# Extra load buffers for the weight stream during the attention of a decoder layer, on eight cores

## What was changed

Three more 4 KB buffers take part before the attention ends: `compressor` (KB 100, where the compressor's second input `cmp_in1` lay) from the first `br` unit on; `turned` (KB 84, the temporaries 6 and 7), which before was the fourth of the `tmp` group; and `queries` (KB 104, where `us`, the own rows of the input, lay). `compressor` and `queries` take one unit each. Each group's first load carries its waits. The unit `hid2 0 3 1` is loaded twelve places later than its name would put it, and the starts of the other groups shift by one to three places. Some semaphores of the start are used again for the new buffers.

```diff
+LATE = U[("hid2", 0, 3, 1)]
...
-    return front[:behind] + [U[("qa", 0)]] + front[behind:] + AFTER_HIDDEN + list(range(at, UNITS))
+    behind_keys = U[("kv", "vw")] + RAW + 24
+    rest = [u for u in range(at, behind_keys + 1) if u != LATE]
+    return front[:behind] + [U[("qa", 0)]] + front[behind:] + AFTER_HIDDEN + rest + [LATE] + list(range(behind_keys + 1, UNITS))
...
-    "inputs": (U[("kv", "vw")] + RAW + 10, 10),
-    "tables": (U[("kv", "vw")] + RAW + 20, 1),
-    "keys": (U[("kv", "vw")] + RAW + 21, 1),
-    "tmp": (U[("kv", "vw")] + RAW + 26, 4),
-    "merged": (U[("kv", "vw")] + RAW + 46, 1),
+    "compressor": (U[("br", 1, 0, 0)], 1),
+    "inputs": (VW + RAW + 11, 10),
+    "tables": (VW + RAW + 21, 1),
+    "keys": (VW + RAW + 22, 1),
+    "turned": (VW + RAW + 23, 1),
+    "queries": (VW + RAW + 24, 1),
+    "tmp": (VW + RAW + 29, 3),
+    "merged": (VW + RAW + 48, 1),
 }
 MORE_AT = {
...
+    "compressor": (100,),
...
-    "tmp": (72, 76, 80, 84),
+    "turned": (84,),
+    "queries": (104,),
+    "tmp": (72, 76, 80),
     "merged": (96,),
 }
+ONCE = ("compressor", "queries")
...
-            free.append((u - 2 * (u in split), n, u))
+            if n not in once:
+                free.append((u - 2 * (u in split), n, u))
...
+                if at == MORE_RAW["compressor"][0]:
+
+                    sp.wait_ge(units_done, U[("w1", 1, 3)] + 1)
+                if at == MORE_RAW["turned"][0]:
+
+                    sp.wait_ge(key_roped, 4)
+                if at == MORE_RAW["queries"][0]:
+
+                    sp.wait_ge(units_done, U[("gm", 0, 3, 1)] + 1)
+                    sp.wait_ge(v_evac, V_NTH["vw"])
+                    sp.wait_ge(res_ready, 1)
```

More of the change, by code:

```diff
@@ L114, in load_order @@
     behind = front.index(U[("kv", "ks")]) + 1
-    return front[:behind] + [U[("qa", 0)]] + front[behind:] + AFTER_HIDDEN + list(range(at, UNITS))
+    behind_keys = U[("kv", "vw")] + RAW + 24
+    rest = [u for u in range(at, behind_keys + 1) if u != LATE]
+    return front[:behind] + [U[("qa", 0)]] + front[behind:] + AFTER_HIDDEN + rest + [LATE] + list(range(behind_keys + 1, UNITS))
 LOADS = load_order()
 LOAD_AT = {u: n for n, u in enumerate(LOADS)}
+VW = U[("kv", "vw")]
 MORE_RAW = {
@@ L136 @@
     "keys": (112,),
-    "tmp": (72, 76, 80, 84),
+    "turned": (84,),
+    "queries": (104,),
+    "tmp": (72, 76, 80),
     "merged": (96,),
 }
+ONCE = ("compressor", "queries")
+SLOT_NAMES = ["ring"] * RAW + [name for name, kbs in MORE_AT.items() for _ in kbs]
 def buffers(loads, ring, more, pinned, split):
-    free, held, made = [(n - ring, n, None) for n in range(ring)], {}, ring + len(pinned)
+    free, held, made, once = [(n - ring, n, None) for n in range(ring)], {}, ring + len(pinned), []
     slot, nth, before = {}, {}, {}
     for at, u in enumerate(loads):
-        for start, count in more.values():
+        for name, (start, count) in more.items():
             if at == start:
+                once += [made] * (name in ONCE)
                 free += [(-1, made + n, None) for n in range(count)]
@@ L308, in decoder_layer @@
         c_loaded, vec_loaded, con_loaded, rope_loaded = (sem(n) for n in ("c_loaded", "vec_loaded", "con_loaded", "rope_loaded"))
-        early = len(raw) - DC // 2
         loaded = [sem(f"x_then_raw_loaded{k}") for k in range(DC // 2)]
-        half_loaded = sem("half_loaded")
-        x_loaded, raw_loaded = loaded, [sem(f"raw_loaded{i}") for i in range(early)] + loaded
+        x_loaded = loaded
+        half_then_raw_loaded = sem("half_then_raw_loaded")
+        late = len(raw) - len(loaded)
+        raw_loaded = [(half_then_raw_loaded, 16) if name == "compressor" else (c_loaded, 32) if name == "queries" else
+                      (loaded[n - late], 16) if n >= late else (sem(f"raw_loaded{n}"), 0) for n, name in enumerate(SLOT_NAMES)]
         ada_loaded = [sem(f"ada_loaded{i}") for i in range(ADA_RING)]
@@ L364, in wait_raw @@
         def wait_raw(engine, u):
-            engine.wait_ge(raw_loaded[SLOT[u]], 16 * (NTH[u] + (SLOT[u] >= early)))
+            loaded_by, before = raw_loaded[SLOT[u]]
+            engine.wait_ge(loaded_by, 16 * NTH[u] + before)
         def parts(u):
@@ L444, in load_unit @@
                         sp.wait_ge(units_done, v + 1)
-                sp.dma_start(raw[SLOT[u]][:, :], stream[u]).then_inc(raw_loaded[SLOT[u]], 16)
+                sp.dma_start(raw[SLOT[u]][:, :], stream[u]).then_inc(raw_loaded[SLOT[u]][0], 16)
             def load_ada(b):
@@ L457, in _ @@
             sp.dma_start(vec[:, :], vecs).then_inc(vec_loaded, 16)
-            sp.dma_start(raw[SLOT[0]][:, :W], stream[0][:, :W]).then_inc(half_loaded, 16)
-            sp.dma_start(raw[SLOT[0]][:, W:], stream[0][:, W:]).then_inc(raw_loaded[SLOT[0]], 16)
+            sp.dma_start(raw[SLOT[0]][:, :W], stream[0][:, :W]).then_inc(half_then_raw_loaded, 16)
+            sp.dma_start(raw[SLOT[0]][:, W:], stream[0][:, W:]).then_inc(raw_loaded[SLOT[0]][0], 16)
             for k in range(1, DC):
@@ L981, in first_hi @@
             def first_hi():
-                act.wait_ge(half_loaded, 16)
+                act.wait_ge(half_then_raw_loaded, 16)
                 copy(parts(0)[0][:, :W], raw[SLOT[0]][:, :W]).then_inc(hi_ready, 1)
```

## The program it belongs to

```python
f1 = swiglu(modulate(x, sh1, sc1), ffn1_w_in[l], ffn1_w_out[l])           # 1024 -> 2*2816 -> 1024
x = layer_norm(ALPHA * x + 0.5 * g1[:, None, :] * f1, ln1_g[l], ln1_b[l])
h = modulate(x, sh2, sc2) @ w_mix_in[l]
qa, kv_lat, qi, ki, wi, qb, kv6, gb, gm = jnp.split(h, split_points, axis=-1)
ya = dsa_mixer(qa, kv_lat, qi, ki, wi, kv_norm_g[l], w_kv_up[l], pos)      # 8 heads, top-k keys
yb = nsa_mixer(qb, kv6, gb, cmp_pe_k[l], cmp_w1_k[l], cmp_w2_k[l],         # compressed, selected, window
               cmp_pe_v[l], cmp_w1_v[l], cmp_w2_v[l], pos)
gate_a, gate_b = jnp.split(jax.nn.sigmoid(gm.astype(jnp.float32)).astype(x.dtype), 2, axis=-1)
merged = gate_a * (ya @ w_br_a[l]) + gate_b * (yb @ w_br_b[l])
mix = merged @ w_mix_out[l]
x = layer_norm(ALPHA * x + g2[:, None, :] * mix, ln2_g[l], ln2_b[l])
f2 = swiglu(modulate(x, sh3, sc3), ffn2_w_in[l], ffn2_w_out[l])
x = layer_norm(ALPHA * x + 0.5 * g3[:, None, :] * f2, ln3_g[l], ln3_b[l])
```

## Where the time went without the edit

| | before |
|---|---|
| median of 3 runs | 596.33 us (595.87 to 615.89) |
| profiled execution, its own time | 595.52 us |
| its span, slowest core | 593.4 us (cores 589.5 to 593.4) |
| TensorE matmul busy | 575.1 us (97%) |
| VectorE / ScalarE / GpSimd busy | 347.2 / 202.1 / 37.6 us |
| HBM read | 141.90 MB, mean 240 GB/s |
| chain that ended last | PE 87%, DMA 6%, DVE 3%, SPq 2% |
| granted TensorE clock, all cores | 0.992 to 0.998 |

### One profiled run, no edit

One profiled execution on the slowest core, in us unless ns is written; L12 is line 12 of the kernel. 1 busy time (PEld: TensorE's weight loads), 2 busy tenths in 40 slices (PEclk: granted clock), 3 DMA queues, 4 the chain that ended last, 5 costly groups with the idle time before them and its releaser, 6 DMA issues.

```text
span 593.4 us, 7217 instructions; the slowest of 8 cores (589.5 to 593.4 us)
## 1 busy us (share of the span) xinstructions
PE 575.1 (97%) x2799; PEld 412.4 (70%) x2799; DVE 347.2 (59%) x551; ACT 202.1 (34%) x314; POOL 37.6 (6%) x49
## 2 busy tenths in 40 slices
PE   8799999999999999999999999999999999999994
PEld 6578788888888888888888888775466655533431
DVE  3597446745665665565566658799799682220002
ACT  3254462221233233212223336533626275241110
POOL 0000000000000000000000001105354000000000
PEclk9989999999999999999999999999999999999998
DMA  8999962867776866866869874346998997999992
GB/s 220 299 323 335 322 225 106 261 196 216 213 196 222 242 214 209 237 212 207 238 201 265 250 253 135 105 116 191 281 252 256 323 333 261 291 332 336 316 327 99
DMA packets 39781, 142.63 MB, mean 240 GB/s; under 512 B 4546, under 2 KB 4802, under 8 KB 39748
## 3 DMA queue, kind: packets, MB, share of 16 engines
q1 hardware_dynamic: 39748, 142.18, 77.4%
HBM read 141.90 MB, written 0.26 MB: 240 GB/s over the span
## 4 chain that ended last, share of the span: by engine, by line
PE 87%; DMA 6%; DVE 3%; SPq 2%; ACT 1%; issue 1%; DVEq 0%; ACTq 0%
PE bank L573 20%; PE bank L574 19%; PE bank L575 19%; PE bank L596 13%; DMA raw<-stream 6%; PE bank L633 2%; PE bank L640 2%; PE bank L641 2%; PE bank L755 1%; PE bank L854 1%; SPq L450 1%; PE bank L833 1%; PE bank L690 1%; PE bank L895 1%; PE bank L687 1%; PE bank L812 1%
## 5 line engine op out<-in xcount | busy, mean ns | idle before, releaser
L977 ACT ACTIVATE w_hi<-raw 128x1024 fp32r<-128x1024 f32 (+1 forms) x76 | 79.2, 1044 | 160.8 <-PE bank L575 135.5
L1285 DVE TENSOR_TENSOR w_lo<-raw,w_hi 128x1024 fp32r<-128x1024 f32 x70 | 85.7, 1225 | 80.3 <-ACT w_hi L977 79.9
L573 PE MATMUL bank<-u_hi,w_hi 128*128 128x512 f32 x328 | 128.3, 391 | 0.7 <-ACT tmp L1039 0.7
L574 PE MATMUL bank<-u_lo,w_hi 128*128 128x512 f32 x328 | 127.7, 389 | 0.0
L575 PE MATMUL bank<-u_hi,w_lo 128*128 128x512 f32 x328 | 127.6, 389 | 0.0
L1308 DVE SCALAR_TENSOR_TENSOR ada<-ada,c_act 128x1024 f32<-128x1024 f32 x72 | 86.4, 1219 | 10.9 <-ACT c_act L1030 8.0
L573 PEld LDWEIGHTS bank<-u_hi,w_hi 128*128 128x128 f32 x328 | 61.6, 188 | 17.5 <-issue 3.6
L575 PEld LDWEIGHTS bank<-u_hi,w_lo 128*128 128x128 f32 x328 | 61.6, 188 | 12.8
L574 PEld LDWEIGHTS bank<-u_lo,w_hi 128*128 128x128 f32 x328 | 61.6, 188 | 12.6
L573 PE MATMUL bank<-h_hi,w_hi 128*128 128x512 f32 x176 | 68.7, 390 | 0.0
L574 PE MATMUL bank<-h_lo,w_hi 128*128 128x512 f32 x176 | 68.5, 389 | 0.0
(11 more groups left out here) (291 smaller groups left out, 683.0 us busy)
## 6 DMA issues: line engine op xcount, KB each, us to landing
raw<-stream SPq DMA_DIRECT2D x118, 512.0 KB, 8.8
ada<-w_ada_t SPq DMA_DIRECT2D x72, 512.0 KB, 6.0
raw_ada<-stream SPq DMA_DIRECT2D x20, 512.0 KB, 11.1
raw_inputs<-stream SPq DMA_DIRECT2D x20, 512.0 KB, 18.7
raw_xa<-stream SPq DMA_DIRECT2D x16, 512.0 KB, 8.6
raw_tmp<-stream SPq DMA_DIRECT2D x8, 512.0 KB, 16.5
raw_pinned<-stream SPq DMA_DIRECT2D x4, 512.0 KB, 6.5
xa<-x_t SPq DMA_DIRECT2D x3, 512.0 KB, 11.5
```

What stands on the lines that cost most here:

```text
L573: mm(psum[:, :], hi[:, w], x_hi[:, k, :], start=k == 0, stop=False)
L574: mm(psum[:, :], hi[:, w], x_lo[:, k, :], start=False, stop=False)
L977: return nc.scalar.activation(to, of, ACT.Copy, scale=scale)
L1285: tt(lo[:, :], raw[SLOT[u]][:, :], hi[:, :].bitcast(F32), ALU.subtract).then_inc(lo_ready, 1)
```

## Forecast, written ahead of the run

The prediction took weight loads, not TensorE, to bound the kernel from about 460 us. The last load landing 3.4 to 5.2 us later, taken as 4.3 us, gave 596.3 + 4.3 = 600.6 us, range 595.8 to 603.5 us.

## Timing with the edit

Run time went up by 1.4%.

The kernel after takes 605.12 us (median) against 596.69 us before: 1.0144 times the time, 95% interval 1.0099 to 1.0189. It is slower by 8.4 us, outside the stated range, and by about twice what was forecast.

The account below looks back on a forecast made before the run.

Parts of the forecast that it names:

- the loads bind the end: From about 460 us to the end, weight loads and not TensorE bound the kernel; last load lands 20.13 us after issue.
- TensorE does not feel the stall at first: Nothing of the last 82 units flows before 456.9 us, but TensorE wants the branch units only at 498 us.
- the late unit: 36th in the queue held until 456.9 us; lands near 515 us, wanted after 521 us, so costs nothing.
- the load time ends 3.4 to 5.2 us later: At the end, the last load lands at 587.5 to 589.3 us, against 584.1 us before.
- The sum: From 456.9 us, 82 units of 524,288 bytes at 333 GB/s take 129.1 us, plus 1.5 us of latency.
- 1.5 us of latency: Added at the restart of loads at 456.9 us, ahead of the 129.1 us for 82 units.
- The premise that the DMA engines carry 333 GB/s whenever they are full: From about 460 us to the end, the rate used to price won and lost DMA time.
- the gap near 500 us: Between 490 and 505 us no buffer is free: 261 instead of 333 GB/s, 3.2 us to win.
- 3.2 + 1.8: DMA time to win: 3.2 us between 490 and 505 us, up to 1.8 us in the stretch behind it.
- seven units: Between 445 and 460 us the kernel before moved 3.84 MB at 256 GB/s; after, nothing flows before 456.9 us.
- the extra buffers would fill the gap near 500 us: Three more buffers hold 4.7 us of transfers, enough to fill the gap that starts at 490 us.
- its way to a faster kernel: Shorter stall at 456.9 us, its units made good, only the filled gap counts: 596.3 - 3.2 = 593.1 us; no separate chance.

## Afterwards

### Why the prediction was right on the cause and wrong on the size

**The main cause of the measured outcome is one wait in SyncE's queue.** In the kernel after, the first load into the compressor's buffer waits for the last `w1` unit, and SyncE issues in order, so it and the 81 units behind it, all from the branch weights on, are held. SyncE is held for 19.2 us, until 455.8 us, and between 438 and 458 us the core loads 38 GB/s instead of 249. The kernel before with that one wait added, and nothing else, took 1.0159 times as long as without it (interval 1.0111 to 1.0207); the whole change took 1.0144 times as long. With all three buffers kept, but the compressor's opened 15 places later for a branch unit moved there, where its wait holds nothing back, the kernel took 591.36 us in one execution, where the kernel before took 592.05 to 593.99 us on the same chip. Without the compressor's buffer, but with the other two and the late unit, it took 0.9973 times before. With that wait alone made 6.9 us shorter, the kernel before took 6.1 us less than with the whole wait (595.26 against 601.32 us by the medians).

**That the loads bind the end: right.** In the trace after, the last load is issued at 574.4 us, lands 19.3 us later, and 1.95 us of products follow. The DMA page of the Trainium skill ("DMA: Bandwidth & Descriptors", Anatomy of one DMA — SWDGE (gpsimd) path) says that the DMA engines do not wait on semaphores and that any such wait happens on the issuing sequencer before dispatch. The trace agrees, on SyncE's queue: the 19.2 us stand as a wait of SyncE's queue, and the DMA engines run dry behind it (0.12 of the time busy between 438 and 458 us; before, 0.90).

**That TensorE does not feel the stall at first: right.** It is fully busy from 438 to 458 us in both kernels, and the branch products start at 498.4 us before and 497.2 us after. The price comes 100 us later. The loads run at 321 to 336 GB/s from 475 to 580 us without a pause and still don't catch up: from 555.3 us on TensorE waits for them.

**That the late unit (`hid2 0 3 1`, loaded twelve places late) costs nothing: right.** In the trace after, its load is issued at 500.9 us and TensorE multiplies with it from 525.0 us on. The variant without the compressor's buffer keeps the late unit and is faster than before by 1.6 us.

**That the load time ends 3.4 to 5.2 us later: wrong, and this is the step that failed.** The sum set 82 units at a flat 333 GB/s (129.1 us, plus 1.5 us of latency) against the measured end of the kernel before. One side was a stream at its best rate, the other a real one with its slack. The premise that the DMA engines carry 333 GB/s whenever they are full did not hold in the kernel before: from 505 to 520 us they were busy 0.99 of the time and carried 294 GB/s. In the trace after, the 82 units take from 455.8 to 593.7 us, 137.9 us, which is 42.99 MB at 312 GB/s. The 7.3 us beyond the sum lie in stretches that the peak rate hides. Four windows of this trace are:

```profile
445.00:460.00 15.00, 15.00 (x102) 9.37 (x102) 14.55 (x25) 8.72 (x14) 7.00 (x6) 1.00 0.13 30
460.00:475.00 15.00, 14.58 (x89) 8.94 (x88) 9.73 (x23) 3.89 (x11) 0.00 (x0) 1.00 1.00 302
...
520.00:535.00 15.00, 15.00 (x84) 5.66 (x82) 2.01 (x4) 5.52 (x12) 0.00 (x0) 1.00 0.99 321
...
580.00:595.00 15.00, 13.51 (x45) 3.50 (x42) 0.00 (x0) 0.00 (x0) 0.00 (x0) 1.00 0.69 248
```

Up to 460 us 0.45 MB come in, in 4.2 us, for which 1.4 us would do: 2.8 us, of which 1.5 were in the sum as latency. No run shows that term; what the trace shows in its place is these 2.8 us, with the first of the 82 units landing 5.3 us after its issue. From 460 to 475 us 302 GB/s instead of 333 cost 15 x 31/333 = 1.4 us. The seven windows from 475 to 580 us (323, 336, 330, 321, 333, 329 and 325 GB/s) cost 15 x 34/333 = 1.5 us. At the end, 3.72 MB take 13.7 us instead of 11.2: 2.5 us, because the busy share of the 16 DMA engines falls off before the last unit has landed (0.99 from 582 to 586 us, 0.95 to 590 us, 0.15 from there to 594 us). Together 8.2 us, less the 1.5: 6.7 of the 7.3 us. Most of the rest is what was moved beside the units: 313 GB/s flowed over the 137.9 us where the units make 312.

A sum of differences between two measured streams has no such hole, as slack of that kind stands on both sides. By the two traces, core 5 lost 20 x (249 - 38)/333 = 12.7 us between 438 and 458 us and 17 x (321 - 290)/333 = 1.6 us up to 475 us; it regained 30 x (333 - 277)/333 = 5.0 us between 490 and 520 us. That leaves 9.3 us, and the last load landed 9.6 us later. The first and the last term could be estimated from the trace before, though the bounds of the first are chosen here with the trace after at hand. There 249 GB/s flowed in the 20 us that the stall empties, and the gap near 500 us was worth 3.2 + 1.8 = 5.0 us at most; 20 x 249/333 - 5.0 = 10.0 us. Loads already issued still flowed into the stall (20 x 38/333 = 2.3 us, by the trace after); less those it is 7.7 us, where the medians lie 8.4 us apart. The prediction named "seven units" that flowed before between 445 and 460 us, 3.84 MB or 11.5 us of load time, but the sum did not use them. Less the 5.0 us they make 6.5 us, still too few, as the engines also stand empty from 440 to 445 us, where 221 GB/s flowed before.

**That the extra buffers would fill the gap near 500 us: right as a fact, wrong as a gain.** It is filled after the change (333 instead of 277 GB/s), but it is filled just as well (332 GB/s) in the kernel before with the wait alone and no extra buffer, since the backlog does it. Without the stall, the buffers are worth 1.6 us (two of them, 0.9973) and not the 3.2 us that the prediction gave them as its way to a faster kernel. It priced them by DMA time alone. Once the loads are in time, the chain ends with 17.37 us of TensorE's own products and no load in it. The third buffer adds nothing that these runs can tell: 591.36 us with it, 590.84 to 592.27 us without.

### What to carry to other kernels

An in-order load queue makes the place of a wait worth more than the buffer that it opens: ask for every new buffer when its wait is satisfied, and whether the loads behind it had been issued earlier than that. Give the buffer to a load further back whose neighbours wait that long anyway. Price a shift of a saturated stream by what the two streams move in each stretch, both measured, never by a peak rate on one side against a measured end on the other. And look at the next bound: filling a gap of 5 us of load time was worth 1.6 us here.

### What the runs showed of the hardware

The DMA engines can stand empty for 15 us (after, they carried 0 GB/s from 440 to 450 us and 3 GB/s from there to 455.8 us) with no sign of it in the row of TensorE, and the page's slices show it only in the DMA and GB/s rows. The columns of the slices are 15.1 us each after the change:

```profile
GB/s 208 296 326 333 323 211 159 251 186 206 243 218 168 242 243 174 247 211 200 223 208 273 268 218 107 174 62 256 278 69 174 311 337 333 315 328 340 318 337 84
```

The figure to look for is the 69 in the 30th slice (437 to 452 us); before, no slice from the 28th to the 39th was below 191. (The 62 in the 27th slice is no sign of the change: SyncE issues nothing from 384.3 to 401.5 us in either kernel, and before this falls on two slices, 105 and 116.)

With all eight cores loading at once, one core's 16 DMA engines at a busy share of about 1.0 carried 300 to 349 GB/s over windows of 15 us between 460 and 565 us, on any core, in the trace after and in that of the kernel with the wait alone. The DMA page of the Trainium skill ("DMA: Bandwidth & Descriptors", Specifications) gives about 358 GB/s as the HBM limit per core; none of these windows reached it. At the very end it was passed: from 586 to 590 us after, when cores 0, 2, 4 and 6 carried only 10 to 93 GB/s, cores 1, 3 and 5 carried 402, 376 and 374 GB/s. So here it was no ceiling for a core once others had done.

A busy TensorE in a load-bound tail says little. From 580 to 595 us it counts 13.51 of 15 us as busy with 45 matmuls; a window that TensorE fills by itself, 535 to 550 us, has 74:

```profile
535.00:550.00 15.00, 15.00 (x74) 5.18 (x72) 0.85 (x2) 1.96 (x4) 0.00 (x0) 1.00 1.00 333
```

Count the matmuls, not the busy time, to see who is waiting.
